# Router logits of a mixture-of-experts encoder with the router weights stationary and the channel halves folded

## The chip, the cores and the metric

The kernel runs on one core of a Trainium2 chip. The metric is device time in microseconds (us), from the program's start to its end on that core. The core's engines run side by side and meet at semaphores: TensorE (PE in the rows; its weight loads are PEld), VectorE (DVE), ScalarE (ACT), GpSimd (POOL) and SyncE (SP), which here issues nearly all transfers. Each program below was written with its order and its waits by hand; no scheduler moves anything.

## The reference

A two-layer encoder on 256 tokens of width 1024, all in float32. Layer 0 has an attention mixer, layer 1 a convolution module, and each layer ends with a mixture of 64 experts of which each token takes 8. What the change touches is the first line of that last part, the router's scores:

```
scores = sigmoid(hf @ router_w)                  # (256, 1024) @ (1024, 64)
sel    = scores + router_b
# best 4 of 8 groups, then the best 8 experts in them: idx, gates
y      = sum over chosen experts of gates * (silu(xb @ w_gate[e]) * (xb @ w_up[e])) @ w_down[e]
shared = (silu(hf @ ws_gate) * (hf @ ws_up)) @ ws_down
```

## The kernel before, in words

`moe(l)` is called once for each layer. The normalized input is kept as `hT`: 128 channels on the partitions, eight chunks `k`, 256 tokens along the free axis. `norm_pe` makes it with 16 transposes (line 210), and DVE (L198) and ACT (L174) copy it out of PSUM with scale and shift.

Then TensorE's program runs in this order:

- L1424, the router: for each of the two token halves `t` and each chunk `k` one product with `hT[:, k, tokens of t]` (128x128) as the stationary operand and the router weights `RW[:, k, :]` (128x64) as the moving one, 16 products in all, summed in bank 4. The semaphore `logits_done` goes up behind them.
- L1431, 16 transposes of `hT` in four groups of four, one group to each of banks 0 to 3 (`hb_done`). ACT copies them out as `H_hi` (L1182), DVE takes the remainder as `H_lo` (L1270).
- a wait for the three loads of the shared expert's weights (`sh_in`), and `shared_gate_up(0)` (L1437): 8 products with 512 moving columns.
- a wait for `mask_ready`, and small products that count the tokens of each expert (L1447 to L1451), then `shared_gate_up(1)`, the first gathers (L1414) and the loop over pairs of experts (L1534, L1513, L1414, L1572).

Beside it, ACT takes the sigmoid of bank 4 when `logits_done` is up (L1177), and DVE then runs the choice of experts from L1230 to the mask (L1258), the gates, and `H_lo`. Each engine's instructions run in the order in which they are written. SP loads the router's weights, the shared expert's (L1112 to L1114) and the first pair of experts at the start of `moe`; every later pair is issued in `load`, which waits for TensorE to be through with the buffer (`gu_done`, `d_done`).

A product of float32 operands shows in the trace as two records, so that the 16 router products are x32 in a row; a float32 transpose shows as one.

Of the kernel before, what the change touches and what calls it, by code (L numbers as in the profile page):

```python
# [5 lines left out]
P = 128  # L6
# [3 lines left out]
ALU = mybir.AluOpType  # L10
# [5 lines left out]
KC = D // P  # L16
T = 256
TT = T // P
# [11 lines left out]
E_N, FF, GROUPS, GROUPS_ON = 64, 256, 8, 4  # L30
# [42 lines left out]
def build_encoder(nc, x, c, norm1_w, norm2_w, ada_w, ada_b, w_in, q_a_norm_w, kv_a_norm_w,  # L73
# [5 lines left out]
    with ctx:  # L79
        def sb(name, shape, dt=F32):  # L80
            return ctx.enter_context(nc.sbuf_tensor(name, shape, dt))

        banks = [ctx.enter_context(nc.psum_tensor(f"bank{i}", [P, 512], F32)) for i in range(8)]
# [3 lines left out]
        ident = con[:, C_ID:C_ID + P]  # L87
        X = sb("X", [P, TT, D])
        hT = sb("hT", [P, KC, T])
        ring = sb("ring", [P, 4 * SLOT_W])  # L90
        W = sb("W", [P, W_COLS])
# [45 lines left out]
        def carve(n):  # L137
            a = wpos[0]
            wpos[0] += n
            assert wpos[0] <= W_COLS  # L140
            return W[:, a:a + n]
# [14 lines left out]
        def norm_sems(tag):  # L156
            return {k: sem(f"{tag}_{k}") for k in
                    ("squared", "mean", "rstd", "xn", "turned", "h_dve", "h_act")}
# [43 lines left out]
        def norm_dve(dve, s, l, which):  # L202
            scale_rows(dve, s)
            modulate_dve(dve, s, l, which)
# [800 lines left out]

        def moe(l):
            ns = norm_sems(f"moe{l}_norm")
            names = ("router_in gate_in consts_set logits_done score_ready mask_ready hb_done hb_hi hb_lo "
                     "sh_in sgu_done sg_ready su_ready suT_done suT_ready ssd_done pos_done pos_ready "
                     "first_done table_ready pgT_done pgT_ready pgb_done pgb_ready own_dve "  # L1010
                     "pick_ready gate_hi pt_done pT_ready ga_done xg_act xg_dve gu_done silu_done u_ready "
                     "uT_done uT_ready d_done o_hi o_lo sc_done y_done gated").split()
            (router_in, gate_in, consts_set, logits_done, score_ready, mask_ready, hb_done, hb_hi, hb_lo,
             sh_in, sgu_done, sg_ready, su_ready, suT_done, suT_ready, ssd_done, pos_done, pos_ready,
             first_done, table_ready, pgT_done, pgT_ready, pgb_done, pgb_ready, own_dve,
             pick_ready, gate_hi, pt_done, pT_ready, ga_done, xg_act, xg_dve, gu_done, silu_done, u_ready,
# [6 lines left out]
            RW = carve(KC * E_N).rearrange("p (k e) -> p k e", k=KC)  # L1023
# [4 lines left out]

            SU = W[:, 0:512].rearrange("p (t j f) -> p t j f", t=TT, j=2)
            SSG = W[:, 512:1024].rearrange("p (t f) -> p t f", t=TT)  # L1030
            SUT = W[:, 1024:1536].rearrange("p (j t) -> p j t", j=2)

            reused = carve(KC * QS)
# [34 lines left out]
            def down(w, j, h):  # L1068
                return w[:, 2 * KC * FF:].rearrange("p (j n) -> p j n", j=2)[:, j, 512 * h:512 * h + 512]
# [32 lines left out]
            with nc.Block() as block:  # L1102
# [71 lines left out]
                def _(act):  # L1174
# [8 lines left out]
                    for t in range(TT):  # L1183
                        act.wait_ge(sgu_done, t + 1)
                        act.activation(SSG[:, t], banks[6 + t][:, 0:FF], ACT.Silu).then_inc(sg_ready, 1)

# [37 lines left out]
                def _(dve):  # L1224
                    own = Chain(dve, own_dve)
                    norm_dve(dve, ns, l, 1)
                    dve.wait_ge(con_in, 16)
                    dve.wait_ge(router_in, 32)
                    dve.wait_ge(score_ready, 1)
                    own.link(dve.tensor_tensor(sel, score, RB.unsqueeze(1).broadcast_to([P, TT, E_N]), ALU.add))  # L1230

                    for t in range(TT):
                        for g in range(GROUPS):
                            last = dve.max(top2[:, t, g, :], sel[:, t, g * PER_G:(g + 1) * PER_G])
# [38 lines left out]
                    def shared_hidden(t):  # L1273
                        dve.wait_ge(sg_ready, t + 1)
                        dve.tensor_tensor(SU[:, t].rearrange("p j f -> p f j"),
                                          SSG[:, t].rearrange("p (f j) -> p f j", j=2),
                                          banks[6 + t][:, FF:2 * FF].rearrange("p (f j) -> p f j", j=2),
# [45 lines left out]
                    dve.wait_ge(suT_done, 1)  # L1323
                    dve.tensor_copy(SUT, banks[5][:, :].rearrange("p (j t) -> p j t", j=2)).then_inc(suT_ready, 1)

# [80 lines left out]
                def _(pe):  # L1406
# [12 lines left out]
                    norm_pe(pe, ns)  # L1419
                    wait_h(pe, ns)  # L1420
                    pe.wait_ge(router_in, 32)
                    for t in range(TT):
                        for k in range(KC):
                            last = pe.matmul(banks[4][:, t * E_N:(t + 1) * E_N], hT[:, k, t * P:(t + 1) * P],  # L1424
                                             RW[:, k, :], start=(k == 0), stop=(k == KC - 1))
                    last.then_inc(logits_done, 1)

                    for g in range(4):
                        for k in range(4):
                            kk = 4 * (g % 2) + k  # L1430
                            last = pe.transpose(banks[g][:, k * P:(k + 1) * P],  # L1431
                                                hT[:, kk, (g // 2) * P:(g // 2 + 1) * P], ident)
                        last.then_inc(hb_done, 1)
# [16 lines left out]
                    for t in range(TT):  # L1450
                        last = pe.matmul(banks[4][0:E_N, 256:257], mask[:, t, :], ones[:, 0:1],  # L1451
                                         start=(t == 0), stop=(t == 1))
# [7 lines left out]
                    for j in range(2):  # L1460
                        for t in range(TT):
                            last = pe.transpose(banks[5][:, j * T + t * P:j * T + (t + 1) * P], SU[:, t, j, :], ident)
# [4 lines left out]
                    def shared_down():  # L1467
# [7 lines left out]
                        for t in range(TT):  # L1475
                            for h in range(2):
                                if t and h:
                                    pe.wait_ge(pgT_ready, 1)
                                for j in range(2):
                                    last = pe.matmul(banks[2 * t + h][:, :], SUT[:, j, t * P:(t + 1) * P],  # L1480
                                                     down(shared, j, h), start=(j == 0), stop=False,
# [103 lines left out]
                    for b in range(4):  # L1585
                        last = pe.matmul(banks[b][:, :], zeros[:, :], pick[:, 0].rearrange("p t s -> p (t s)"),  # L1586
                                         start=False, stop=True, skip_group_check=True)
# [258 lines left out]
        with phase("moe0"):  # L1846
            moe(0)
        with phase("conv"):
            conv()
        with phase("moe1"):  # L1850
            moe(1)
# [53 lines left out]
```

## Time and profile before

| | us |
|---|---|
| median of 3 runs | 1491.4 |
| lowest, highest | 1489.27, 1492.62 |
| the profiled execution | 1489.8 |
| its span | 1487.6 |

The profile shows one execution. Its span starts with the first recorded instruction and ends with the last; 2.2 us of that execution's time lie around it. The mean granted clock of TensorE is 0.972 of its full speed. The clock has two levels in the rows, 1.00 (2.4 GHz) and 0.50 (1.2 GHz). Times in the rows count from the span's start, and a share or clock belongs to the stretch named in its row.

The two calls of `moe` lie at 197.8 to about 754 us (layer 0) and from 922.3 us to the end (layer 1).

### The profile page before, as it was taken

What the parts mean: (1) busy time and instruction counts of PE and PEld (TensorE: products, weight loads), DVE (VectorE), ACT (ScalarE), POOL (GpSimd) and SP (SyncE); (2) the same over time, 40 slices, a digit from 0 to 9 for tenths busy, and PEclk for the clock granted to TensorE, in tenths of its full rate; (3) what the DMA queues carried; (4) which work ended last, traced back from release to release, by engine and by line L of the source; (5) the groups of instructions that cost most, each with busy time, mean ns of one, the idle gap of its engine ahead of it and who ended that gap; (6) DMA issues with size and microseconds to landing.
All of it is one profiled execution on the core that took longest, in us unless ns stands there. A gap on an engine that the chain in (4) does not pass through costs nothing. (4 is left out here: it accounts for less than half of the span.)

```text
span 1487.6 us, 18758 instructions
## 1 busy us (share of the span) xinstructions
PE 1411.2 (95%) x6860; PEld 742.3 (50%) x6860; DVE 527.8 (35%) x1227; ACT 277.3 (19%) x539; POOL 33.3 (2%) x41
## 2 busy tenths in 40 slices
PE   4999979999999999999969988999999999999996
PEld 1445455454545445454559743645454454545453
DVE  1367243232222323232327943423223232323223
ACT  1036320111111111111130430211111111111111
POOL 3020000000000000000010000000000000000000
PEclk8899979999999999999989999899999999999998
DMA  9969863999999999999870575589999999999990
GB/s 348 360 238 324 352 249 156 365 413 411 415 416 416 400 422 408 418 419 407 330 267 0 198 269 212 235 323 403 416 406 414 416 415 418 404 412 419 417 395 31
DMA packets 88159, 510.93 MB, mean 343 GB/s; under 512 B 23736, under 2 KB 25831, under 8 KB 29359
## 3 DMA queue, kind: packets, MB, share of 16 engines
q1 hardware_dynamic: 84191, 507.81, 85.0%
q10 hardware_dynamic: 3552, 2.24, 0.5%
q8 instruction: 29, 0.48, 0.1%
q0 software_dynamic: 368, 0.25, 0.1%
q14 instruction: 19, 0.16, 0.0%
HBM read 507.20 MB, written 3.06 MB: 343 GB/s over the span
## 5 line engine op out<-in xcount | busy, mean ns | idle before, releaser
L1572 PE MATMUL bank<-ring,W 128*64 128x512 f32 x1056 | 241.1, 598 | 0.0
L1534 PE MATMUL bank<-ring,W 128*64 128x512 f32 x1088 | 239.3, 592 | 0.9 <-DVE W L1321 0.9
L1534 PE MATMUL bank<-ring,hT 128*64 128x512 f32 x1024 | 225.2, 592 | 0.0
L1414 PE MATMUL bank<-pick,split 128*128 128x256 f32 x1120 | 166.6, 292 | 0.0
L1379 DVE SCALAR_TENSOR_TENSOR split<-bank,W,split 128x512 fp32r<-128x512 f32 x132 | 99.1, 751 | 190.1 <-ACT split L1212 185.5
L1353 DVE TENSOR_TENSOR W<-W,bank 128x256 f32<-128x256 f32 x66 | 40.9, 620 | 353.9 <-ACT W L1202 353.9
L1534 PEld LDWEIGHTS bank<-ring,W 128*64 128x64 f32 x1088 | 78.8, 137 | 154.7 <-issue 154.7
L1534 PEld LDWEIGHTS bank<-ring,hT 128*64 128x64 f32 x1024 | 73.6, 137 | 146.2 <-issue 146.2
L1513 PE MATMUL bank<-split,pickT 128*128 128x512 f32 x528 | 140.6, 408 | 3.3 <-DVE split L1379 3.3
L1414 PEld LDWEIGHTS bank<-pick,split 128*128 128x128 f32 x1120 | 142.2, 190 | 1.0 <-issue 1.0
L1212 ACT ACTIVATE split<-bank,W 128x512 fp32r<-128x512 f32 x132 | 90.7, 687 | 244.4 <-PE bank L1572 244.4
L1513 PEld LDWEIGHTS bank<-split,pickT 128*128 128x128 f32 x528 | 94.3, 188 | 74.4 <-issue 57.0
L1572 PEld LDWEIGHTS bank<-ring,W 128*64 128x64 f32 x1056 | 69.9, 136 | 121.8 <-issue 113.1
L1202 ACT ACTIVATE W<-bank 128x256 f32<-128x256 f32 x66 | 25.3, 384 | 412.1 <-PE bank L1534 412.1
L1762 DVE SCALAR_TENSOR_TENSOR W<-W 128x256 f32<-128x256 f32 x173 | 69.0, 471 | 0.0
L1803 PE MATMUL bank<-hT,ring 128*128 128x256 f32 x256 | 61.5, 403 | 1.2 <-DVE hT L198 1.2
L1803 PEld LDWEIGHTS bank<-hT,ring 128*128 128x128 f32 x256 | 61.2, 336 | 1.5 <-DVE hT L198 1.5
L831 PE MATMUL bank<-ring,hT 128*128 128x512 f32 (+1 forms) x128 | 56.5, 601 | 2.8 <-ACT hT L174 2.8
L1363 DVE TENSOR_REDUCE W<-bank 64x1 f32<-64x2 f32 x132 | 20.8, 158 | 103.7 <-PE bank L1546 102.9
L283 PE MATMUL bank<-ring,gate_bc 128*32 128x512 f32 x192 | 31.4, 737 | 19.6 <-DMA ring<-in_ada_w 19.6
L1368 DVE COPY W<-bank 128x256 f32<-128x256 f32 x66 | 28.0, 424 | 39.3 <-PE bank L1554 39.3
L831 PEld LDWEIGHTS bank<-ring,hT 128*128 128x128 f32 x128 | 25.2, 200 | 32.5 <-issue 29.7
(246 smaller groups left out, 1037.1 us busy)
## 6 DMA issues: line engine op xcount, KB each, us to landing
ring<-in_exp_w_gate SPq DMA_DIRECT2D x132, 1024.0 KB, 9.2
ring<-in_exp_w_up SPq DMA_DIRECT2D x132, 1024.0 KB, 11.5
ring<-in_exp_w_down SPq DMA_DIRECT2D x132, 1024.0 KB, 9.9
ring<-in_ada_w SPq DMA_DIRECT2D x48, 1024.0 KB, 6.9
ring<-in_pw_w SPq DMA_DIRECT2D x4, 2048.0 KB, 10.3
ring<-in_w_in SPq DMA_DIRECT2D x4, 1952.0 KB, 12.9
ring<-in_w_out SPq DMA_DIRECT2D x1, 4096.0 KB, 16.2
ring<-in_pw_w SPq DMA_DIRECT2D x1, 4096.0 KB, 16.7
```

The source lines that it names most:

```text
L283: last = pe.matmul(bank[32 * q:32 * q + 32, :], c_rep[:, k, :], ada_buf(n)[:, 512 * q:512 * q + 512], start=(k == 0), stop=(k == KC - 1))
L831: last = pe.matmul(banks[4 * t + n][:, 0:w], hT[:, k, t * P:(t + 1) * P], WIN[:, k, c0:c0 + w], start=(k == 0), stop=(k == KC - 1))
L1212: act.activation(O_hi[:, 512 * h:512 * h + 512], banks[6 + h][:, :], ACT.Copy, scale=gslot[:, 0:1]).then_inc(o_hi, 1)
L1353: dve.tensor_tensor(U.rearrange("p j f -> p f j"), SG.rearrange("p (f j) -> p f j", j=2), banks[4][:, FF:2 * FF].rearrange("p (f j) -> p f ...
L1368: dve.tensor_copy(UT, banks[5][:, 0:2 * P].rearrange("p (j s) -> p j s", j=2)).then_inc(uT_ready, 1)
L1379: dve.scalar_tensor_tensor(O_lo[:, cols], banks[6 + h][:, :], gslot[:, 0:1], O_hi[:, cols].bitcast(F32), ALU.mult, ALU.subtract).then_inc( ...
L1414: last = pe.matmul(bank[:, k * QS:(k + 1) * QS], h[:, t, kk * P:(kk + 1) * P], pick[:, v, t, :], start=(t == 0 and h is H_hi), stop=(t == ...
L1513: last = pe.matmul(banks[2 * t + h][:, :], pickT[:, t * P:(t + 1) * P], part[:, 512 * h:512 * h + 512], start=False, stop=False, skip_grou ...
L1534: last = pe.matmul(banks[4][64 * b:64 * b + 64, :], xgT[v][:, k, c0:c0 + 64], gu(slot(2 * u + b), k), start=(k == 0), stop=(k == KC - 1))
L1572: last = pe.matmul(banks[6 + h][64 * b:64 * b + 64, :], UT[:, j, 64 * b:64 * b + 64], down(slot(2 * u + b), j, h), start=(j == 0), stop=(j ...
L1762: ins = dve.scalar_tensor_tensor(Y[:, m], G[:, m, w:w + T], taps[:, w, m:m + 1], Y[:, m], ALU.mult, ALU.add)
L1803: last = pe.matmul(banks[m][:, s * T:(s + 1) * T], PW1(k)[:, s * D + m:(s + 1) * D:KC], hT[:, k, :], start=(k == 0), stop=(k == KC - 1))
```

## The change

The router's product is turned around. `RW[:, k, :]` (128x64) is now the stationary operand and `hT[:, k, :]` (128x256, all tokens) the moving one. The result has experts on the partitions, 64 of them, so two products fit side by side in one bank: the even chunks `k` are summed into partitions 0 to 63 of bank 5, the odd ones into partitions 64 to 127. That makes 8 products. DVE copies the bank to SBUF (`halves`), and two products with a stationary 128x128 piece of `halves` and a moving 128x64 operand `fold`, the identity matrix's two 64-column halves added together, add the two partial sums and put the tokens back on the partitions of bank 4. From the sigmoid on everything is as before. The two products stand behind the first four of the 16 transposes.

```diff
+            halves = W[:, 512:512 + T]
+            fold = W[:, 512 + T:512 + T + E_N]
 ...
                     own = Chain(dve, own_dve)
                     norm_dve(dve, ns, l, 1)
                     dve.wait_ge(con_in, 16)
+                    dve.wait_ge(ns["turned"], 4)
+                    own.link(dve.tensor_tensor(fold, ident[:, 0:E_N], ident[:, E_N:2 * E_N], ALU.add))
+                    dve.wait_ge(halves_done, 1)
+                    dve.tensor_copy(halves, banks[5][:, 0:T]).then_inc(halves_kept, 1)
                     dve.wait_ge(router_in, 32)
                     dve.wait_ge(score_ready, 1)
 ...
                     pe.wait_ge(router_in, 32)
-                    for t in range(TT):
-                        for k in range(KC):
-                            last = pe.matmul(banks[4][:, t * E_N:(t + 1) * E_N], hT[:, k, t * P:(t + 1) * P],
-                                             RW[:, k, :], start=(k == 0), stop=(k == KC - 1))
-                    last.then_inc(logits_done, 1)
+                    for k in range(KC // 2):
+                        for a in range(2):
+                            last = pe.matmul(banks[5][E_N * a:E_N * (a + 1), 0:T], RW[:, 2 * k + a, :],
+                                             hT[:, 2 * k + a, :], start=(k == 0), stop=(k == KC // 2 - 1))
+                    last.then_inc(halves_done, 1)
 
                     for g in range(4):
+                        if g == 1:
+
+                            pe.wait_ge(halves_kept, 1)
+                            for t in range(TT):
+                                last = pe.matmul(banks[4][:, t * E_N:(t + 1) * E_N], halves[:, t * P:(t + 1) * P],
+                                                 fold, start=True, stop=True)
+                            last.then_inc(logits_done, 1)
                         for k in range(4):
                             kk = 4 * (g % 2) + k
                             last = pe.transpose(banks[g][:, k * P:(k + 1) * P],
```

On TensorE, from the normalization's transposes to the first shared pass, the order before (`con` holds the identity, `W` the router weights and the copied halves, `x16` counts instructions):

```order
L210 MATMUL bank<-con,W 128x128 x16
L1424 MATMUL bank<-W,hT 128x64 x16
L1431 MATMUL bank<-con,hT 128x128 x16
L1437 MATMUL bank<-W,hT 128x512 x8
L1447 MATMUL bank<-W,con 128x64
L1448 MATMUL bank<-W,con 128x64
```

The same place in the changed kernel:

```order
L210 MATMUL bank<-con,W 128x128 x16
L1430 MATMUL bank<-hT,W 64x256 x8
L1444 MATMUL bank<-con,hT 128x128 x4
L1439 MATMUL bank<-W 128x64 x2
L1444 MATMUL bank<-con,hT 128x128 x12
L1450 MATMUL bank<-W,hT 128x512 x8
L1460 MATMUL bank<-W,con 128x64
L1461 MATMUL bank<-W,con 128x64
```

Sixteen products of 64 columns became eight of 256 and two of 64, and four transposes moved ahead of the two.

On DVE, between the copies of `hT` and the choice of experts, before:

```order
L191 TENSOR_SCALAR W<-X,small 128x1024 x2
L198 TENSOR_SCALAR hT<-bank,AB 128x256 x4
L1230 TENSOR_TENSOR W<-W 128x128
L1234 MAX W<-W 128x8 x16
L1236 TENSOR_TENSOR W<-W 128x16
```

and in the changed kernel:

```order
L191 TENSOR_SCALAR W<-X,small 128x1024 x2
L198 TENSOR_SCALAR hT<-bank,AB 128x256 x4
L1231 TENSOR_TENSOR W<-con 128x64
L1233 COPY W<-bank 128x256
L1236 TENSOR_TENSOR W<-W 128x128
L1240 MAX W<-W 128x8 x16
```

Two instructions were put in ahead of the first step of the choice; nothing else moved.

## Rows read from the trace of the kernel before

**Rows 1.** The page, busy time of the engines, share of the span, instructions.

```profile
PE 1411.2 (95%) x6860; PEld 742.3 (50%) x6860; DVE 527.8 (35%) x1227; ACT 277.3 (19%) x539; POOL 33.3 (2%) x41
```

**Rows 2.** Windows: length, busy per engine, clock, DMA share, GB/s; SP's longest wait.

```profile
226.00:244.00 18.00, 17.56 (x84) 9.65 (x82) 5.33 (x17) 1.56 (x3) 0.00 (x0) 1.00 0.01 3
...
400.00:430.00 30.00, 30.00 (x156) 14.77 (x154) 8.69 (x20) 4.69 (x8) 0.00 (x0) 1.00 1.00 406
...
SPq L230 <- PE bank L1534: 431.3, 62, 39.8
```

**Rows 3.** Timeline of PE, layer 0: start, length, line, count, idle before, releaser.

```profile
207.35 7.06 PE L1424 MATMUL bank<-W,hT 128*128 128x64 f32 x32 [1.16 <-DVE hT L198]
214.20 3.61 PE L1431 MATMUL bank<-con,hT 128*128 128x128 f32 x16
217.61 7.07 PE L1437 MATMUL bank<-W,hT 128*128 128x512 f32 x16
224.52 0.33 PE L1447 MATMUL bank<-W,con 128*128 128x64 f32 x2
...
237.40 7.09 PE L1534 MATMUL bank<-ring,W 128*64 128x512 f32 x32 [0.44 <-DVE W L1321]
```

**Rows 4.** Timeline of PE, the same stretch of layer 1.

```profile
931.78 4.62 PE L1424 MATMUL bank<-W,hT 128*128 128x64 f32 x32 [1.16 <-DVE hT L198]
936.19 3.62 PE L1431 MATMUL bank<-con,hT 128*128 128x128 f32 x16
939.60 7.88 PE L1437 MATMUL bank<-W,hT 128*128 128x512 f32 x16
947.32 0.33 PE L1447 MATMUL bank<-W,con 128*128 128x64 f32 x2
```

**Rows 5.** Windows of both layers: PE, PEld, DVE, ACT, POOL; the clock third from last.

```profile
208.00:213.00 5.00, 5.00 (x26) 5.00 (x25) 0.00 (x0) 0.55 (x1) 0.00 (x0) 0.50 1.02 429
214.50:217.50 3.00, 3.00 (x16) 3.00 (x15) 2.48 (x22) 1.89 (x4) 0.00 (x0) 0.50 1.00 421
218.00:224.00 6.00, 6.00 (x15) 2.63 (x14) 5.38 (x23) 1.72 (x2) 0.00 (x0) 1.00 1.01 421
927.00:930.60 3.60, 3.60 (x16) 3.22 (x16) 1.78 (x4) 1.02 (x2) 0.32 (x3) 0.50 0.98 365
932.50:934.00 1.50, 1.50 (x16) 1.50 (x15) 0.00 (x0) 0.48 (x1) 0.00 (x0) 1.00 1.02 431
935.00:937.50 2.50, 2.50 (x14) 2.50 (x14) 0.62 (x6) 0.43 (x2) 0.00 (x0) 0.50 1.03 436
...
939.60:941.30 1.70, 1.70 (x3) 0.68 (x3) 1.50 (x8) 1.44 (x2) 0.00 (x0) 0.50 1.03 424
```

**Rows 6.** PEld in the loop (timeline); groups by line: busy, mean ns.

```profile
239.13 0.17 PEld L1534 LDWEIGHTS bank<-ring,W 128*64 128x64 f32 x2 [0.26 <-issue]
...
L1534 PEld LDWEIGHTS bank<-ring,W 128*64 128x64 f32 x1088 | 78.8, 137 | 154.7 <-issue 154.7
...
L1368 DVE COPY W<-bank 128x256 f32<-128x256 f32 x66 | 28.0, 424 | 39.3 <-PE bank L1554 39.3
```

**Rows 7.** Timeline of ACT and DVE, layer 0, from the sigmoid to the counts.

```profile
214.44 0.28 ACT L1177 ACTIVATE W<-bank 128x128 f32<-128x128 f32 x1 [5.89 <-PE bank L1424]
...
221.19 0.23 DVE L1258 TENSOR_SCALAR W<-W 128x128 f32<-128x128 f32 x1
...
222.88 2.48 DVE L1270 TENSOR_TENSOR split<-bank,split 128x512 fp32r<-128x512 f32 x4
...
227.35 0.15 DVE L1293 TENSOR_TENSOR gate_parts<-W,gate_parts 128x8 fp32r<-128x8 f32 x1
```

**Rows 8.** Last load of the shared weights: SP's two issues, and issue to landing.

```profile
200.09 0.89 SPq L1114 DMA_DIRECT2D W<-in_sh_w_down  x1
...
924.53 1.06 SPq L1114 DMA_DIRECT2D W<-in_sh_w_down  x1
...
DMA to landing us min/median/max: 11.9/12.0/12.1
```

More of the change, by code:

```diff
@@ L1007, in moe @@
             ns = norm_sems(f"moe{l}_norm")
-            names = ("router_in gate_in consts_set logits_done score_ready mask_ready hb_done hb_hi hb_lo "
+            names = ("router_in gate_in consts_set halves_done halves_kept logits_done score_ready mask_ready hb_done hb_hi hb_lo "
                      "sh_in sgu_done sg_ready su_ready suT_done suT_ready ssd_done pos_done pos_ready "
@@ L1012, in moe @@
                      "uT_done uT_ready d_done o_hi o_lo sc_done y_done gated").split()
-            (router_in, gate_in, consts_set, logits_done, score_ready, mask_ready, hb_done, hb_hi, hb_lo,
+            (router_in, gate_in, consts_set, halves_done, halves_kept, logits_done, score_ready, mask_ready, hb_done, hb_hi, hb_lo,
              sh_in, sgu_done, sg_ready, su_ready, suT_done, suT_ready, ssd_done, pos_done, pos_ready,
```

## The prediction

> **What bounds the kernel now.** I read the page's busy times first: TensorE is busy for 95% of the span, the next engine for 35% [rows 1]. That alone says nothing about one stage, so I went to windows. In the expert loop TensorE is busy for all of 30 us out of 30, at full clock; but the DMA engines show a share of 1.00 there too, at 406 GB/s [rows 2]. Which of the two paces the loop decides whether time saved ahead of it survives. SP's waits answer: its issue of the next gate and up weights waited 62 times, 431.3 us in all, for TensorE to finish with the buffer [rows 2], and no wait of TensorE for these loads appears in the loop. Between 226 and 244 us, ahead of the first issue of the loop, the DMA engines carry next to nothing (share 0.01) [rows 2]. So the first loads are long there, the loop's issues hang on TensorE's progress, and whatever TensorE saves ahead of the loop moves the whole loop, and what follows it, forward by as much.
>
> Then TensorE's timeline around the router, in each layer. In layer 0 the 32 router records start at 207.35 and the transposes behind them at 214.20, the shared pass at 217.61, the counting products at 224.52, with no idle time in between [rows 3]. The stretch from the first router record to L1447 is 17.17 us. In layer 1 the same stretch is 931.78 to 947.32, 15.54 us [rows 4]. It is the same work, so I looked at the clock. In layer 0 it is 0.50 (1.2 GHz) through router and transposes, and 1.00 (2.4 GHz) in the shared pass; in layer 1 it is 1.00 while the router starts, falls to 0.50 before 935, and is still 0.50 in the first 1.70 us of the shared pass [rows 5]. One router record takes 6.85 / 32 = 0.214 us at 0.50, and TensorE's weight loads are busy for every bit of that window (5.00 of 5.00 us) [rows 3, 5]: this stage loads a 128x128 float32 weight for every 64 columns it moves.
>
> **The new router products.** Their form, a 128x64 weight in one column half with the other half's product beside it, is that of L1534 in the loop, with 256 columns in place of 512. There 32 records take 7.09 us [rows 3], which is 16 steps of two records at 0.43 us (6.88) and a tail of 0.2; the two weight loads of a step take 0.17 us and 0.26 us stay idle [rows 6]. With half the columns a step is 0.215 us, still longer than 0.17. Sixteen records are 8 steps: 1.72 us at 1.00, 3.44 us at 0.50, where the old ones took 3.4 (half of 6.85) and 6.85.
>
> **The copy and the wait.** The two adding products wait for DVE's copy of 128x256 from PSUM: 0.424 us for the same form at L1368 [rows 6], the 0.2 us tail ahead of it, and 0.15 us that I estimate for two hand-overs; the nearest is ACT's sigmoid, which starts 0.03 us after the modelled end of the router (214.41 to 214.44) [rows 3, 7]. Sum 0.77 us. It is covered by the four transposes if these run at 0.50 (3.41 / 16 = 0.213 each, 0.85 us) [rows 3]; at 1.00 they take half, 0.43, and 0.34 us of waiting shows. So this step costs 0.77 to 0.85 us. DVE has nothing else to do then (busy 0.00 of 5.00 us during the old router) [rows 5], and building `fold` lies in that idle time, ahead of `halves_done`; cover lost, it would cost its own 0.2 us or so.
>
> **The adding products.** Two products with 128x128 weights and 64 columns are the old router's form: 4 records, 0.86 us at 0.50, 0.43 at 1.00. The other 12 transposes: 2.56 or 1.28 us.
>
> **The clock** sets what these come to, and the old trace doesn't show it for the new order. What it shows: it rose in layer 0 at the end of 3.4 us of transposes, never in the 6.85 us of old router products ahead of them; in layer 1 it had risen after 3.60 us of transposes and then fell while old router products ran without a gap [rows 5]. The loop, made of products like the new ones, runs at 1.00 [rows 2]. So I expect the new products to raise or hold the clock where the old ones kept it down. Three cases per stretch, each with the shared pass of 6.91 us (217.61 to 224.52) behind it:
> - all at 1.00: 1.72 + 0.77 + 0.43 + 1.28 = 4.20 us to the shared pass. Here a new wait is late: the shared weights' last load is issued at 200.09 and 924.53 and lands about 12.0 us later [rows 8], at 212.1 and 936.5 or so, 4.7 to 4.85 us after the router's start. The stretch is 4.85 + 6.91 = 11.76.
> - router at 0.50, then 1.00: 3.44 + 0.77 + 0.43 + 1.28 + 6.91 = 12.83.
> - 0.50 up to the shared pass: 3.44 + 0.85 + 0.86 + 2.56 + 6.91 = 14.62; with a slow start of the shared pass as in layer 1 (7.72 in place of 6.91) 15.43.
>
> **Who else could be late.** The mask is ready at 221.42, 7.0 us after the router's end at 214.41 [rows 3, 7]. In the new order 12 transposes and the shared pass follow the adding products: 1.28 + 6.91 = 8.2 us, so 1.2 us are left, where before there were 3.1. `H_lo` ends at 225.36 and the last pick at 227.50 [rows 7], 11.0 and 13.1 us after the logits; TensorE wants both only after the second shared pass, at some 8.2 + 1.0 + 6.6 = 15.8. No new wait there. POOL and SP run as before.
>
> **The sum.** Layer 0 starts its router at 0.50 before, and nothing ahead of it changes: 17.17 - 12.83 = 4.3 us. Layer 1 began at 1.00 in this execution, layer 0 at 0.50 after the same 16 transposes, so I take the middle of both: 15.54 - 11.76 = 3.8 and 15.54 - 12.83 = 2.7, mean 3.25. Together 7.6 us: 1489.8 - 7.6 = 1482.2 against the profiled execution. That one is 1.6 us faster than the median of 1491.4, so the forecast for a median is **1483.8 us**. Its own range: 4.3 + 1.7 = 6 us if one shared pass keeps some of its slow start, 5.4 + 3.8 = 9.2 us if both layers run at 1.00.
>
> **Rivals.**
> 1. The clock cares only that TensorE is busy, so the new products do no more for it than the old: 0.50 up to the shared pass in both layers. Gain 17.17 - 14.62 = 2.55 and 15.54 - 14.62 = 0.92, 3.5 us: 1487.9; with two slow starts 1.7 + 0.1 = 1.8 us, 1489.6. For it: new and old both leave no gaps. Against it: the old fall in layer 1 happened without a gap. The Trainium skill ("TensorE: Matmul & The Clock Gate", What's actually happening) says that the throttled state is the default and that activity releases it; had busy time been meant, layer 0's 5.00 busy of 5.00 us at 0.50 [rows 5] speaks against it. Chance 0.16.
> 2. The weight loads come out from under the products: 16 loads of 137 ns [rows 6] are 2.2 us more per layer, gain 7.6 - 4.4 = 3.2 us, 1488.2. Against it: a step of L1534, two records and two loads, takes 0.43 us, and the shared pass, which has one record of 512 columns to a step, takes the same (6.91 / 16 = 0.43) [rows 3]. The Trainium skill ("TensorE: Matmul & The Clock Gate", What overlaps and what doesn't) lets a load overlap with running products only when the row group differs, and both column halves use all rows; the trace of L1534 doesn't agree. Chance 0.04.
> 3. The DMA engines, at a share of 1.00 in the loop, pace it after all and swallow the gain, or the choice of experts comes over 1.2 us later than I think: no change, 1491.4. Against it: SP's 431.3 us of waiting for TensorE. Chance 0.05.
> 4. Slower: the wait and the narrow adding products leave the clock at 0.50 into the shared pass. Each us of it at 0.50 costs half a us; the whole pass costs 6.91 us. With the 3.5 us gained in front (rival 1), it turns against the change once the two passes together spend over 6.9 us at 0.50 beyond what they need to start; with both passes slow throughout it gives 2 x 6.91 - 3.5 = 10.3 us more, 1501.7. For it: the 1.70 us at 0.50 in layer 1. Against it: the clock rose within 1.7 us of the pass there. Chance 0.03.
>
> **How the numbers follow.** The forecast has 0.72. The likeliest time is 1483.8. The range takes the forecast's 6 to 9.2 us (1485.4 to 1482.2), down by another 1.7 for the spread of the runs before and up to rivals 1 and 2: 1480.5 to 1488.8. A measurement here tells some 0.2% (3 us) from no change. Faster by more: forecast, and most of rivals 1 and 2, 0.85. Within 0.2%: the rest of these and rival 3, 0.12. Slower 0.03.
>
> **What would show it.** In the changed trace, the eight router products should take 3.4 us in layer 0 (steps of 0.43 at 0.50), or 1.7 if the clock is up; the first shared pass should start 5.9 us after the router's start, not 10.3, at a clock of 1.00, and in layer 1 perhaps wait for the load of the shared weights. The copy should take 0.42 us, the wait for it under 0.4. The loop's pairs should be as long as before. I am wrong if the clock stays at 0.50 through the 12 transposes, if TensorE waits for the mask, or if the 7 us are there at the first pair and gone at the last.

## The result, and the profile after

The changed kernel takes 1479.76 us (median of 20 runs, 1475.73 to 1487.83); the kernel before, run as often beside it, takes 1488.76 (1482.76 to 1494.08). The ratio is 0.9942, 95% interval [0.9929, 0.9955]: 8.6 us of 1488.76, between 6.7 and 10.6. The forecast was 1483.8 with a range of 1480.5 to 1488.8, so the sign was right and the time lies 0.7 us below the range.

The profiled execution took 1479.28 us, with a span of 1477.3. The page's first part again, for [rows 1]:

```profile
PE 1402.3 (95%) x6836; PEld 732.0 (50%) x6836; DVE 529.4 (36%) x1231; ACT 276.7 (19%) x539; POOL 33.3 (2%) x41
```

TensorE is 8.9 us less busy, DVE 1.6 us more. TensorE's timeline in layer 0, for [rows 3] (the router is now L1430, the adding products L1439, the transposes L1444, the shared pass L1450, the counting products L1460):

```profile
203.25 1.95 PE L1430 MATMUL bank<-hT,W 128*64 128x256 f32 x16 [1.16 <-DVE hT L198]
205.13 0.65 PE L1444 MATMUL bank<-con,hT 128*128 128x128 f32 x4
205.78 0.66 PE L1439 MATMUL bank<-W 128*128 128x64 f32 x4
206.28 1.48 PE L1444 MATMUL bank<-con,hT 128*128 128x128 f32 x12
208.04 7.14 PE L1450 MATMUL bank<-W,hT 128*128 128x512 f32 x16 [0.28 <-DMA W<-in_sh_w_down]
215.01 0.33 PE L1460 MATMUL bank<-W,con 128*128 128x64 f32 x2
```

and in layer 1, for [rows 4]:

```profile
926.85 1.95 PE L1430 MATMUL bank<-hT,W 128*64 128x256 f32 x16 [1.16 <-DVE hT L198]
...
931.52 7.14 PE L1450 MATMUL bank<-W,hT 128*128 128x512 f32 x16 [0.16 <-DMA W<-in_sh_w_down]
938.50 0.33 PE L1460 MATMUL bank<-W,con 128*128 128x64 f32 x2
```

The stretch from the first router record to the counting products is 11.76 us in layer 0 (203.25 to 215.01) and 11.65 in layer 1 (926.85 to 938.50), against 17.17 and 15.54: 5.4 and 3.9 us less. The windows, for [rows 5] and [rows 2], show the clock (third from last):

```profile
198.50:202.00 3.50, 3.50 (x16) 3.19 (x16) 1.72 (x4) 1.02 (x2) 0.49 (x3) 0.50 1.01 390
203.40:205.00 1.60, 1.60 (x16) 1.08 (x14) 0.00 (x0) 1.05 (x1) 0.00 (x0) 1.00 1.01 425
205.20:206.90 1.70, 1.70 (x14) 1.47 (x15) 0.47 (x2) 0.42 (x2) 0.00 (x0) 1.00 1.02 429
...
922.10:925.60 3.50, 3.50 (x16) 3.19 (x16) 1.72 (x4) 1.02 (x2) 0.28 (x2) 0.50 1.01 385
927.00:928.60 1.60, 1.60 (x16) 1.08 (x14) 0.00 (x0) 1.05 (x1) 0.00 (x0) 1.00 1.00 420
...
300.00:330.00 30.00, 30.00 (x156) 14.79 (x154) 8.78 (x20) 4.69 (x8) 0.00 (x0) 1.00 1.01 419
```

In both layers the normalization's transposes run at 0.50 and the router already at 1.00. So both layers are the first of the three cases in the prediction, the one that the shared weights' load ends. The loop still has TensorE busy for all of 30 us. DVE's part, for [rows 6] and [rows 7]:

```profile
205.30 0.42 DVE L1233 COPY W<-bank 128x256 f32<-128x256 f32 x1 [2.88 <-PE bank L1430]
...
213.19 0.23 DVE L1264 TENSOR_SCALAR W<-W 128x128 f32<-128x128 f32 x1
...
214.88 2.48 DVE L1276 TENSOR_TENSOR split<-bank,split 128x512 fp32r<-128x512 f32 x4
```

The copy takes 0.42 us. The mask is there at 213.42, 1.6 us ahead of the products that want it.

The spans differ by 10.3 us and the two stretches by 9.3. The other 1.0 us is what is left of larger differences in stretches that the change doesn't touch: the router of layer 0 starts 4.1 us earlier (207.35 to 203.25), and the time from layer 0's counting products to layer 1's router is 4.6 us longer (224.52 to 931.78, against 215.01 to 926.85). The loop is not where this arises: from the first pair's first product to the last pair's it takes 494.8 us before and 494.7 after in layer 0. It arises behind the loop, where TensorE waits longer ahead of the products that close `moe` and those run slower, first before, then after:

```profile
752.90 1.19 PE L1586 MATMUL bank<-pick,zeros 128*128 128x512 f32 x4 [1.62 <-issue]
745.14 1.97 PE L1599 MATMUL bank<-pick,zeros 128*128 128x512 f32 x4 [3.45 <-issue]
```

and where the clock of layer 1's first products is 0.93 (761.40 to 793.00), against 1.00 in the same place before (768.50 to 800.00). One profile of each is therefore no measure of the gain; the 20 runs are.

### The profile page after: what moved, and what is told of

Its sections match the earlier page's. It is cut to its first block and busy times, and to the rows that moved or that the text cites. A ratio compares the mean times of both kernels' runs of the same rounds, so it can differ in the third digit from the quotient of the medians.

```text
span 1477.3 us, 18720 instructions
## 1 busy us (share of the span) xinstructions
PE 1402.3 (95%) x6836; PEld 732.0 (50%) x6836; DVE 529.4 (36%) x1231; ACT 276.7 (19%) x539; POOL 33.3 (2%) x41
## 5 line engine op out<-in xcount | busy, mean ns | idle before, releaser
L1420 PE MATMUL bank<-pick,split 128*128 128x256 f32 x1120 | 166.8, 292 | 0.0
L1420 PEld LDWEIGHTS bank<-pick,split 128*128 128x128 f32 x1120 | 142.3, 190 | 1.0 <-issue 1.0
L1198 ACT COPY hT<-bank 128x512 f32<-128x512 f32 x34 | 20.0, 587 | 114.9 <-PE bank L1420 114.9
```

The source lines that it names most:

```text
L1420: last = pe.matmul(bank[:, k * QS:(k + 1) * QS], h[:, t, kk * P:(kk + 1) * P], pick[:, v, t, :], start=(t == 0 and h is H_hi), stop=(t == ...
```

## The experiments

Every ratio below is against the kernel before, run in the same comparison. "Stretch" is always first router record to counting products.

### Both kernels profiled again

No edit. [rows 3] and [rows 4] had shown the old router once at 0.50 and once at 1.00, and the question was how much of the gain was this.

> The kernel before, unchanged, profiled once more. Theory A (old router products keep or let the clock down, and the level at which they begin is a matter of the execution): the level at the start of the two routers may differ from the first profile (0.50 and 1.00 there), but the 16 transposes behind the old products run at 0.50 in both layers, and the stretch from the first router record to the counting products is between 15.4 and 17.3 us in each. Rival B (the first profile caught the old kernel at a bad moment): at least one layer has transposes at 1.00 and a stretch near 3.4 + 1.8 + 6.9 = 12.1 us. Time: the same as the kernel before, within 0.2%.

Measured: ratio 0.9994 [0.9969, 1.0019], a median of 1486.99 us, and a profiled execution of 1479.44 us, the fastest of its ten and as fast as the changed kernel. TensorE's timeline in layer 0 of that execution:

```profile
204.89 3.76 PE L1424 MATMUL bank<-W,hT 128*128 128x64 f32 x32 [1.16 <-DVE hT L198]
208.48 1.92 PE L1431 MATMUL bank<-con,hT 128*128 128x128 f32 x16
210.24 7.04 PE L1437 MATMUL bank<-W,hT 128*128 128x512 f32 x16
217.11 0.33 PE L1447 MATMUL bank<-W,con 128*128 128x64 f32 x2
```

and windows of it in both layers:

```profile
205.00:208.40 3.40, 3.40 (x32) 3.40 (x33) 0.00 (x0) 1.09 (x1) 0.00 (x0) 1.00 1.01 422
208.60:210.10 1.50, 1.50 (x16) 1.50 (x15) 0.98 (x11) 1.20 (x3) 0.00 (x0) 1.00 1.01 426
...
925.20:928.60 3.40, 3.40 (x32) 3.40 (x33) 0.00 (x0) 1.08 (x1) 0.00 (x0) 1.00 1.01 426
```

The stretch is 12.22 us in layer 0 and 12.21 in layer 1 (the old router 3.59, the transposes 1.76, the pass 6.87). Theory A falls in the form it had, and rival B's case is what was seen: the old products do not always keep the clock down. The clock stayed at 1.00 through them here in both layers, where it fell during them in layer 1 of the first profile. In an execution like this one the change has 0.2 to 0.6 us to gain per layer (12.2 against the 11.65 to 12.05 of the changed kernel's profiles).

> The changed kernel, unchanged, profiled once more. Theory A: the stretch is 11.7 us (router at 1.00) or 12.8 us (router at 0.50, then 1.00) in each layer, never 14.6 or more. Rival B (the 11.8 and 11.7 us of its first profile were luck): a stretch with transposes at 0.50, 14.6 us. Time: 8 to 10 us less than the kernel before.

Measured: 1479.28 us, ratio 0.9927 [0.9889, 0.9965]; stretches 11.81 and 12.05 us. A third profile of the changed kernel, from the last comparison:

> The changed kernel again, on the chip of the next two, to set them against it. Theory C: 8 to 9 us below the kernel before, stretches of 11.7 to 12.9 us in both layers of its profile.

1481.21 us, ratio 0.9945 [0.9922, 0.9967], stretches 11.90 and 11.80. So in three profiles of the changed kernel, six routers, the stretch lies between 11.65 and 12.05; in two of the old one, four routers, between 12.2 and 17.2. The spread of the old kernel's times (1477.11 to 1496.58 in the last comparison, against 1478.21 to 1485.20) fits that; in the first comparison the two spread alike (1482.76 to 1494.08, against 1475.73 to 1487.83).

Outside the two stretches the two old executions took 1457.1 and 1455.0 us (time less both stretches), the three changed ones 1455.9, 1455.7 and 1454.7, so what sets them apart lies mostly in the stretches. Parts of the rest differ and nearly cancel. From layer 0's counting products to layer 1's router the changed kernel took 711.4 to 711.8 us in all three profiles, the old one 707.3 and 708.0. From layer 1's counting products to the end it took 537.1 to 538.8, the old one 540.3 and 540.1. Why is open.

### The old products as extra work

```diff
                     last.then_inc(halves_done, 1)
+                    for t in range(TT):
+                        for k in range(KC):
+                            pe.matmul(banks[7][:, t * E_N:(t + 1) * E_N], hT[:, k, t * P:(t + 1) * P],
+                                      RW[:, k, :], start=(k == 0), stop=(k == KC - 1))
```

> The changed kernel with the 16 old products added behind the eight new ones, written to a bank where nothing reads them: extra work only. Theory A (64-column products against a 128x128 weight let the clock fall): the extra records take 3.4 us if they run at 1.00 and up to 6.9 at 0.50, the clock falls to 0.50 during or after them in at least one layer, the transposes behind run at 0.50, and the stretch grows by 4 to 6 us per layer over the changed kernel; time 1487 to 1491. Rival B (the clock asks only that TensorE is busy): no fall, 3.4 us more per layer less the wait for the shared weights of 0.2 us and the cover that the extra products give the copy (0.3 us): 6 us in all, 1485.5.

Measured: 1489.21 us, 9.9 us above the changed kernel's 1479.28 beside it (ratio 0.9995 [0.9976, 1.0015]). The time is theory A's, the profile isn't. Timeline in layer 0 (L1435 are the added products):

```profile
208.05 3.68 PE L1430 MATMUL bank<-hT,W 128*64 128x256 f32 x16 [1.16 <-DVE hT L198]
211.66 3.79 PE L1435 MATMUL bank<-W,hT 128*128 128x64 f32 x32
215.29 0.61 PE L1448 MATMUL bank<-con,hT 128*128 128x128 f32 x4
...
224.31 0.33 PE L1464 MATMUL bank<-W,con 128*128 128x64 f32 x2
```

and windows over the first two rows:

```profile
208.20:211.60 3.40, 3.40 (x16) 1.76 (x15) 0.00 (x0) 1.05 (x1) 0.00 (x0) 0.50 1.00 424
211.80:215.20 3.40, 3.40 (x32) 3.40 (x33) 0.42 (x1) 0.00 (x0) 0.00 (x0) 1.00 1.01 426
```

The new products begin at 0.50, take 3.61 us there, and the clock is up when they end: the 3.44 us and the rise of the prediction's second case. The clock then stays at 1.00 through the old ones behind them, for 3.63 us, and the fall that theory A expected is not there. The stretch is 16.26 us in both layers (208.05 to 224.31), 8.7 us more than the changed kernel's two (11.81 and 12.05). Per layer, 3.6 us of that is the extra work and 1.7 us the new products begun at 0.50 (3.61 in place of 1.88), less about 1 us of waits that the extra work covers. So in this execution, the slowest of its ten at 1492.56 us, it is the level at the router's start, not a fall, that makes the stretches grow by more than the extra work. Another 4 us of its time lie outside the stretches, and how often the other executions began at 0.50 is not shown.

In [rows 5] 6.85 us of old products at 0.50 did not bring the clock up; here 3.6 us of new ones were followed by the rise. These are single executions, and a rule for the clock is not shown by them.

### The copy without cover

```diff
-                        if g == 1:
+                        if g == 0:
                             pe.wait_ge(halves_kept, 1)
```

> The changed kernel with the two adding products ahead of all 16 transposes, so that nothing covers DVE's copy. Theory A (the four transposes hide most of the copy): TensorE waits some 0.6 us for the copy in place of 0.0 to 0.3, and the stretch grows by 0.4 us per layer less the 0.2 us for which it waited for the shared weights: 0.2 to 0.5 us in all, not to be told from the changed kernel in the total time. Rival B (the idle time lets the clock fall): transposes at 0.50 in a layer, 1.5 to 3 us more.

```profile
208.44 0.66 PE L1439 MATMUL bank<-W 128*128 128x64 f32 x4 [0.58 <-DVE W L1233]
```

The row is TensorE's in layer 0, and it waits 0.58 us in layer 1 too. The stretches are 12.30 and 12.21, against 11.81 and 12.05 in the changed kernel's profile from the same comparison. The time is 1480.59 us, ratio 0.9943 [0.9923, 0.9964], not to be told from the changed kernel. The four transposes hide about half a microsecond per layer, and the clock stayed at 1.00 behind this wait in both layers, so rival B falls.

### One product in the pause ahead of the router

If the clock is most of the gain, work that does nothing but fill TensorE's pause of 1.2 us ahead of the old router should earn much of it.

```diff
                     norm_pe(pe, ns)
+                    pe.matmul(banks[7][:, 0:320], ident, X[:, 0, 0:320], start=True, stop=True)
                     wait_h(pe, ns)
```

On the kernel before:

> The kernel before with one product of 320 columns (identity times the residual, written to a bank where nothing reads it) in the 1.2 us in which TensorE waits for the normalized input, between the normalization's transposes and the old router products. It takes nothing away and shortens nothing; it only keeps TensorE at work through the wait. Theory C (the level of the clock when the router begins differs from execution to execution; the old products neither raise it nor always hold it, and most of the change's gain is that the new ones do): with no pause ahead of them the old products begin at, or keep, 1.00 in most executions, the stretch is near 12.2 us where it is, and the time falls to 1481 to 1483, some 6 us below the kernel before. Rival D (the gain is the shorter products, 32 records at 0.11 to 0.21 us against 8 steps): no better than the kernel before, 1487 to 1489.

Measured: 1480.81 us (1477.18 to 1486.56), with 1489.54 for the kernel before beside it: ratio 0.9942 [0.9924, 0.9960]. That is the ratio of the whole change, from a kernel with the old router, untouched, and one product more. Theory C asked for some 6 us and got 8.7; rival D, that the shorter products are the gain, falls. The mean granted clock of a whole execution points to the clock: its median over the twelve executions is 0.979, against 0.973 over the 23 of the kernel before. The profiled execution, at 1486.56 us and a mean clock of 0.973, happened to be the slowest of the twelve, and shows both kinds of layer (L1425 is the old router here, L1420 the product in the pause):

```profile
203.33 1.27 PE L1420 MATMUL bank<-X,con 128*128 128x320 f32 x2
204.69 7.06 PE L1425 MATMUL bank<-W,hT 128*128 128x64 f32 x32
211.54 3.62 PE L1432 MATMUL bank<-con,hT 128*128 128x128 f32 x16
...
930.77 1.27 PE L1420 MATMUL bank<-X,con 128*128 128x320 f32 x2
932.14 4.15 PE L1425 MATMUL bank<-W,hT 128*128 128x64 f32 x32
936.12 1.92 PE L1432 MATMUL bank<-con,hT 128*128 128x128 f32 x16
```

In layer 0 the clock stayed at 0.50 through router and transposes, with the pause filled (the stretch is 17.74 us); in layer 1 it rose shortly after the router began and held (12.61). The row of windows over that router:

```profile
932.30:936.00 3.70, 3.70 (x31) 3.70 (x32) 0.00 (x0) 1.04 (x1) 0.00 (x0) 0.91 1.01 427
```

So by the times and the mean clocks, filling the pause makes short stretches more frequent, not certain. None of the faster executions was profiled: whether more routers begin at 1.00, fewer fall from it, or the rise during them comes sooner is not shown.

On the changed kernel:

> The changed kernel with the same product of 320 columns in the same wait. Theory C: the new products need no help; the stretch stays 11.7 to 12.1 us (12.8 becomes rarer), 1478 to 1480. Rival D: the same. Together with the run on the kernel before: under C the change is worth 1 to 3 us once the pause is filled, under D still 8 to 9.

1478.46 us, ratio 0.9932 [0.9905, 0.9958], stretches 11.91 and 11.89. With the pause filled in both, the change is worth about 2.4 us by the medians (1480.81 to 1478.46), and the two intervals overlap. Theory C asked for 1 to 3 us here and rival D for 8 to 9. The two gains don't add, so for the most part they are one and the same.

### The halves not side by side

```diff
-                            last = pe.matmul(banks[5][E_N * a:E_N * (a + 1), 0:T], RW[:, 2 * k + a, :],
-                                             hT[:, 2 * k + a, :], start=(k == 0), stop=(k == KC // 2 - 1))
+                            last = pe.matmul(banks[5][0:E_N, 0:T], RW[:, 2 * k + a, :],
+                                             hT[:, 2 * k + a, :], start=(k == 0 and a == 0),
+                                             stop=(k == KC // 2 - 1 and a == 1))
...
```

The lines left out make the copy and the adding products use 64 partitions only.

> The changed kernel with all eight products summed one after another in partitions 0 to 63, not side by side; the copy takes 64 partitions and the adding products only turn the result back. Priced from the traces: 16 records of 256 columns in line are 3.4 us at 1.00 in place of 1.7 (6.8 in place of 3.4 at 0.50), so the stretch is 13.1 us (no wait for the shared weights is left, 0.3 us) against 11.8, some 2.6 us for both layers, 1482; 5 to 6 us if the routers begin at 0.50. Theory C: the stretch is the only thing that grows, and the clock is 1.00 at its transposes; the kernel stays faster than the kernel before by 4 to 6 us. Rival D: twice the length of the router takes back most of the gain, and with the hand-over on top the time is at the kernel before's.

Measured: 1483.92 us, ratio 0.9970 [0.9953, 0.9987]. Timeline and window in layer 0:

```profile
205.84 5.12 PE L1430 MATMUL bank<-hT,W 128*64 128x256 f32 x16 [1.16 <-DVE hT L198]
210.90 0.66 PE L1445 MATMUL bank<-con,hT 128*128 128x128 f32 x4
```

```profile
206.00:210.80 4.80, 4.80 (x16) 2.56 (x15) 0.00 (x0) 1.05 (x1) 0.00 (x0) 0.70 1.03 434
```

Sixteen records in line take 5.06 us at a mean clock of 0.70, part at 0.50 and part at 1.00, against 1.88 us for the pairs at 1.00 and 3.61 at 0.50; the stretches are 14.53 and 14.55. The time is 2.7 to 4.6 us above the changed kernel's (1483.92 against 1479.28 to 1481.21 in other comparisons). Not all of that need be the products in line: both routers of this execution began at 0.50, as they did in the experiment with the old products as extra work. The clock rises here too while the products run.

### Both pauses filled, and the loads reordered

The eight products below go ahead of the normalization's transposes, the four behind them; the load of `gate_bc` is issued behind the shared weights, and the down weights get a semaphore of their own, which is waited for ahead of their use.

```diff
+                    for k in range(KC):
+                        pe.matmul(banks[7][:, 0:T], ident, hT[:, k, :], start=(k == 0), stop=(k == KC - 1))
                     norm_pe(pe, ns)
+                    for k in range(4):
+                        pe.matmul(banks[7][:, 0:T], ident, X[:, 0, 0:T], start=True, stop=True)
                     wait_h(pe, ns)
...
-                    pe.wait_ge(sh_in, 48)
+                    pe.wait_ge(sh_in, 32)
```

> A candidate on top of the change. Eight products of 256 columns on old data fill TensorE's wait for the normalization, four more the wait for the normalized input (all to a bank where nothing reads them), and the loads are reordered so that the shared pass waits for the gate and up weights alone. Theory C: the normalization's transposes and the router run at 1.00 in nearly all executions, the transposes end up to 1.8 us earlier, the wait for the shared weights (0.2 to 0.6 us) goes, and the time is 1475 to 1477, with less spread. Rival D or an added delay (a filler that runs at 0.50 takes 6.9 us against a wait of 4.7): no better than the changed kernel, or 2 us worse per layer that begins at 0.50.

1477.24 us, ratio 0.9919 [0.9887, 0.9950], just above the 1475 to 1477 that were expected. Its six runs spread from 1471.02 to 1481.54, where less spread was expected. Again in the last comparison, beside the changed kernel:

> The changed kernel with both waits of TensorE filled and the loads reordered, again. Theory C: the transposes of the normalization and the router at 1.00; 1 to 4 us below the changed kernel (1.2 to 2.4 us in the earlier comparison). If the fillers are worth nothing beyond the change: within 0.5 us of it.

1477.21 us, ratio 0.9914 [0.9884, 0.9943], 4.0 us below the 1481.21 of the changed kernel. The timeline in layer 0 (first profile; L1428 and L1431 are the fillers, L1436 the router, L1456 the pass):

```profile
195.63 3.69 PE L1428 MATMUL bank<-hT,con 128*128 128x256 f32 x16 [1.76 <-PEq L486]
200.28 2.05 PE L210 MATMUL bank<-con,W 128*128 128x128 f32 x16 [0.95 <-DVE W L191]
202.17 1.89 PE L1431 MATMUL bank<-X,con 128*128 128x256 f32 x8
203.99 1.95 PE L1436 MATMUL bank<-hT,W 128*64 128x256 f32 x16
...
208.34 7.04 PE L1456 MATMUL bank<-W,hT 128*128 128x512 f32 x16
```

The normalization's transposes take 2.05 us in place of 3.68, the wait for the shared weights is gone, and the stretch is 11.23 us in both layers of both profiles. With the short filler of the earlier experiment and the same loads:

> The changed kernel with the one product of 320 columns in the second wait only, and the loads reordered. Theory C: no wait for the shared weights any more, stretch 11.2 to 11.5 us at 1.00; 1 to 2 us below the changed kernel, between it and the version with both waits filled.

1478.60 us, ratio 0.9935 [0.9912, 0.9959], stretches 11.21 and 11.21; 2.6 us below the changed kernel, where 1 to 2 were expected. The version with both pauses filled is the fastest here by its medians (1477.24 and 1477.21). This one, at 1478.60, is not to be told from the changed kernel with the short filler alone (1478.46). All these intervals overlap with the changed kernel's, so the order is not settled.

## Why the prediction was off

**TensorE's path and the loop: right as far as the loop goes.** The loop is as full as before and as long (494.8 and 494.7 us in layer 0), so it did not swallow what was saved ahead of it, and rival 3 falls. That what follows the loop moves forward by just as much is not shown: in these profiles layer 1's router came 3.4 to 4.6 us later behind layer 0's counting products than before, and part of this was made up behind it.

**The new products: right.** Eight steps take 1.88 us at 1.00 with their tail (1.72 + 0.2 were forecast) and 3.61 at 0.50 (3.44 + 0.2). Rival 2 is out: the window from 203.40 has TensorE busy with products for all of its 1.60 us and with weight loads for 1.08 of them. The rule that it leaned on, in the Trainium skill ("TensorE: Matmul & The Clock Gate", What overlaps and what doesn't), does not hold for these halves.

**Copy, wait and adding products: right in size.** From the router's start to the adding products 2.53 us (203.25 to 205.78) against 1.72 + 0.77 = 2.49; these take 0.50 against 0.43. The row marks no wait ahead of them, where 0.34 us were forecast for the clock at 1.00. Without cover the wait was 0.58 us.

**The late load: right.** The pass starts 4.79 and 4.67 us after the router, waiting 0.28 and 0.16 us for the last shared weights; 4.7 to 4.85 was the bound. With the loads reordered the wait was gone.

**The base and the range: the larger part of the miss.** The forecast subtracted 7.6 us from 1491.4, the median of three runs. Over 20 runs the old kernel's median is 1488.76, 2.6 us lower, and the difference of the medians is 9.0, 1.4 more than 7.6. These 2.6 and 1.4 us are the 4.0 between 1483.8 and 1479.76. The lower end of the range took in 1.7 us for the spread of three runs, where the runs of the old kernel spread over 11 us.

**The clock: the mechanism half right, and the term mis-sized.** The step of the mechanism that failed is in the sum: "Layer 0 starts its router at 0.50 before, and nothing ahead of it changes: 17.17 - 12.83 = 4.3 us". Nothing ahead of it did change, but the level at the router's start isn't the kernel's, it is the execution's: 0.50 and 1.00 in the first profile, 1.00 in both layers of the second profile of the same kernel, 1.00 in all six routers of the changed one, 0.50 in both layers of three experiments (the old products as extra work, the product in the pause of the kernel before, the halves not side by side). The terms measured 5.4 in place of 4.3 and 3.9 in place of 3.25 in the first pair of profiles. Over the runs the whole gain of 7.6 us that was forecast lies inside the measured 6.7 to 10.6, so the runs don't show its size to be wrong; that it fitted so well is in part luck, as it stood on the levels of one execution.

The other half, that the old products keep the clock down, holds only sometimes: it stayed at 0.50 through 6.85 us of them, fell from 1.00 during them once, and stayed at 1.00 for 3.6 us in both layers of another execution. The gain is then a mean over such cases, and I had read two of them off one profile as if they were the kernel. That it is a gain of the stretch is borne out by all the profiles: the time less both stretches is 1454.2 to 1457.4 us in twelve of the thirteen, whose times run from 1476.63 to 1489.8, and 1460.0 in the slowest, the old products as extra work. What decides the level in an execution stays open.

**Rivals 1 and 4.** Both needed the clock at 0.50 up to the shared pass or into it. None of the profiles of the changed kernel shows it. The Trainium skill ("TensorE: Matmul & The Clock Gate", HAM oscillation — how this bites in real kernels) warns that waits of TensorE put its clock back. The trace agrees for the wait of 6.40 us ahead of the normalization's transposes: the clock fell to 0.50 during it in both layers of the eleven profiles that have it, and the transposes took 3.52 to 3.68 us; in the two in which products fill most of it the clock did not fall, and they took 2.05 to 2.06. For the pause of 1.16 us ahead of the router it is not shown, as the clock was down before it, and the last row of windows of [rows 5] shows the clock down in a stretch without a gap too.

## What to carry to other kernels

Before pricing a stage that follows a pause of TensorE, find its clock in more than one execution: the same instructions took 12.2 and 17.2 us here. If most of the price may be the clock, filling the pause with a discarded product is a one-line test, and in this kernel it earned as much as the rewrite (0.9942 both). And take the base of a forecast from more runs than three where runs of one kernel spread by more than the gain.

## What was not expected of the hardware

The clock in the same stage, of the same kernel, on the same data differs from execution to execution: stretches of 17.17, 15.54, 12.22 and 12.21 us for the kernel before. The old router products neither reliably kept the clock nor raised it (6.85 us at 0.50 with weight loads busy all the time and no rise, twice). During the new router products and the shared pass no profile here shows a fall, and where they began at 0.50 a rise came while they ran or at their end. And 16 records of 128x64 weights in two column halves ran in 1.88 us at 1.00 and in 3.61 at 0.50; in one half, 5.06 us at a mean clock of 0.70.
